# Gated blocks behind three products only, x tiles and taps asked for sooner, tile 0's merge and convolution norm spread over the last steps

**Profile.** One profiled execution on the slowest core, in us unless ns is written; L12 is line 12 of the kernel. 1 busy time (PEld: TensorE's weight loads), 2 busy tenths in 40 slices (PEclk: granted clock), 3 DMA queues, 4 the chain that ended last, 5 costly groups with the idle time before them and its releaser, 6 DMA issues.

```text
span 2452.3 us, 41414 instructions; the slowest of 8 cores (2428.7 to 2452.3 us)
## 1 busy us (share of the span) xinstructions
PE 2305.0 (94%) x14356; PEld 1156.1 (47%) x14356; DVE 1183.8 (48%) x1905; ACT 868.9 (35%) x1185; POOL 449.9 (18%) x512
## 2 busy tenths in 40 slices
PE   6979999999998885899999999999999999999997
PEld 3545555556665543344344444444444444444443
DVE  4545565555655564644534534534534534531522
ACT  3545565555655554323123123123123123121120
POOL 0111121111110000001231231231231231220122
PEclk8989999999999997999999999999999999999999
DMA  6665586676786634879874674574574574464461
GB/s 207 82 110 109 121 150 126 136 140 139 162 148 166 208 127 139 298 221 212 225 266 155 190 257 163 185 259 166 183 259 164 180 261 171 137 257 145 137 218 67
DMA packets 151449, 431.94 MB, mean 176 GB/s; under 512 B 43584, under 2 KB 76352, under 8 KB 122048
## 3 DMA queue, kind: packets, MB, share of 16 engines
q1 hardware_dynamic: 135664, 379.12, 47.7%
q0 software_dynamic: 15584, 50.17, 14.3%
HBM read 421.22 MB, written 70.05 MB: 200 GB/s over the span
## 4 chain that ended last, share of the span: by engine, by line
PE 81%; DMA 5%; DVE 4%; issue 4%; ACT 3%; POOL 1%; SPq 1%; DVEq 0%; POOLq 0%; ACTq 0%
PE pst L377 80%; DMA sb_xT<-xt 1%; ACT sb_F L722 1%; DMA sb_W<-w2b 1%; DMA sb_stg<-xt 1%; ACT L722 1%; SPq L1572 1%; DVE sb_F L1117 1%; DMA sb_W<-w 1%; DMA sb_T<-tabb 1%; POOL sb_E L1412 1%; DVE sb_on L1000 1%; PE pst L486 1%; DVE sb_q L1006 1%; DVE sb_R L1006 0%
## 5 line engine op out<-in xcount | busy, mean ns | idle before, releaser
L377 PE MATMUL pst<-sb_xT,sb_W 128*128 128x512 bf16 x2560 | 598.8, 384 | 36.3 <-DMA sb_W<-w2b 25.9
L377 PE MATMUL pst<-sb_hT,sb_W 128*128 128x512 bf16 x2816 | 610.1, 379 | 0.0
L377 PEld LDWEIGHTS pst<-sb_hT,sb_W 128*128 128x128 bf16 x2816 | 275.5, 98 | 332.3
L722 ACT ACTIVATE sb_q<-pst 128x512 f32<-128x512 f32 x296 | 176.1, 596 | 689.2 <-PE pst L377 658.5
L377 PEld LDWEIGHTS pst<-sb_xT,sb_W 128*128 128x128 bf16 x2560 | 250.3, 99 | 337.7 <-issue 54.7
L377 PE MATMUL pst<-sb_W,sb_xT 128*128 128x256 bf16 (+1 forms) x2272 | 354.6, 312 | 41.1 <-DVE sb_u L1006 23.2
L377 PE MATMUL pst<-sb_W,sb_actb 128*128 128x512 bf16 x1408 | 310.4, 382 | 13.6 <-DVE sb_actb L1000 9.0
L1000 DVE TENSOR_TENSOR sb_actb<-sb_q,pst 128x512 bf16<-128x512 f32 x176 | 121.0, 688 | 384.8 <-PE pst L377 361.4
L377 PEld LDWEIGHTS pst<-sb_W,sb_xT 128*128 128x128 bf16 x2272 | 219.9, 99 | 146.4 <-issue 53.0
L377 PEld LDWEIGHTS pst<-sb_W,sb_actb 128*128 128x128 bf16 x1408 | 137.8, 98 | 185.0 <-issue 23.1
L1499 POOL TENSOR_TENSOR sb_st<-sb_st,sb_pp 128x1 f32<-128x1 f32 x64 | 66.8, 1044 | 749.4 <-DVE sb_st L1003 749.4
(11 more groups left out here) (119 smaller groups left out, 2173.8 us busy)
## 6 DMA issues: line engine op xcount, KB each, us to landing
sb_W<-w2b SPq DMA_DIRECT2D x202, 1024.0 KB, 6.9
sb_T<-tabb SPq DMA_DIRECT2D x64, 632.0 KB, 8.3
w2b<-w POOLq DMA_DIRECT2D x38, 512.0 KB, 9.9
ys<-sb_y SPq DMA_DIRECT2D x64, 256.0 KB, 9.1
sb_cpre<-ys SPq DMA_DIRECT2D x32, 512.0 KB, 7.8
sb_R<-x SPq DMA_DIRECT2D x8, 2048.0 KB, 9.5
out<-sb_R SPq DMA_DIRECT2D x31, 512.0 KB, 5.4
sb_W<-w2b SPq DMA_DIRECT2D x14, 768.0 KB, 4.2
```

The source lines that it names most:

```text
L377: i = pe.matmul(o, lhsT=l, rhs=r, start=s0, stop=s1)
L722: return act.activation(out=out, in_=in_, func=func, **kw)
```

**Old kernel.**

- time, median of 3 runs: 2454.89 us (2453.21 to 2765.13)
- profiled execution: its time, and its span on the slowest core: 2453.97 us, 2452.3 us
- TensorE matmul (PE) busy: 2305.0 us, 94%
- VectorE (DVE) busy: 1183.8 us, 48%
- ScalarE (ACT) busy: 868.9 us, 35%
- GpSimd (POOL) busy: 449.9 us, 18%
- chain that ended last, by engine: PE 81%, DMA 5%, DVE 4%, issue 4%, ACT 3%
- DMA, share of 16 engines: hardware queue 47.7%, software queue 14.3%

**Reference program.**

```python
proj = h @ w_in                       # (4096, 1024) @ (1024, 8192) on each core
q_in, f_logit, i_in, o_gate, glu_v, glu_g, gate_a, gate_b = split(proj)
f = lb + (1 - lb) * sigmoid(f_logit); k = 1 - f; g = log f
q = silu(q_in) * 128 ** -0.5
o = hgrn2_recurrence(q, k, i_in, g)   # 8 heads, 128x128 state, chunks of 64 frames
o = rms_norm(o) * silu(o_gate)
y_a = o @ w_hg_out
u = glu_v * sigmoid(glu_g)
u = silu(layer_norm(causal_depthwise_conv(u, 31 taps)))
y_b = u @ w_conv_out
mixed = sigmoid(gate_a) * y_a + sigmoid(gate_b) * y_b
h = layer_norm(ALPHA * h + mixed @ w_out)
ffn_g, ffn_u = split(h @ w_ffn_in)    # 2816 hidden columns each
h = layer_norm(ALPHA * h + (silu(ffn_g) * ffn_u) @ w_ffn_out)
```

**Patch.** Gated blocks now stand only behind the f, q and A products, six in each of steps 1 to 5 and five in each later step, and none in step 0; convolutions stand behind outputs, v, q and A, at most one at each point. X tiles have a table of their own for when they are issued. Taps for G + 2 are issued with conv G, ahead of the store of G - 1. The half-merges of tile 0 and its shifts, squares and norms go by tables over steps 28 to 31, and four half-merges after the last step alternate between two pairs of banks. Weights 12 to 15 are issued ahead of R(1) and the last store. `out_gate` waits for the outputs and `out_square` for `out_gate`, where it was the other way round; the logarithms of `decays` stand ahead of `out_square`. The second FFN product waits for its hidden blocks in three parts. Blocks 25 and 26 of the weights are cast through memory. In step 0 og's product goes to banks 4 and 5.

```diff
+HALF_AT = {(28, AT_Q): 0, (28, AT_A): 1, (29, AT_F): 2, (29, AT_G): 3, (30, AT_F): 4, (30, AT_A): 5, (31, AT_F): 6,
+           (31, AT_A): 7}
+
+SHIFT_AT = {(28, AT_F): (0, 1), (28, AT_Q): (2, 3), (28, AT_A): (4, 5), (28, AT_V): (6, 7)}
+NORM_AT = {(30, AT_F): (0,), (30, AT_Q): (1, 2), (30, AT_A): (3,), (31, AT_F): (4,), (31, AT_Q): (5, 6), (31, AT_A): (7,)}
+
+X_AT = {1: ((3, 0, 4), (3, 1, 5), (4, 0, 7), (4, 1, 9)), 2: ((5, 0, 11), (5, 1, 13)), 3: ((6, 0, 17), (6, 1, 19)),
+        4: ((7, 0, 23), (7, 1, 25))}
...
     for s in range(NSTEP + 1):
-        first, last = done, min(len(runs), int(4 + (len(runs) - 4) * (s + 1) / CLAST))
-        glu.append(min(done, 4 * NBLK))
+        glu.append(g)
+        ng = min(4 * NBLK, 4 + 6 * s if s < 6 else 34 + 5 * (s - 5)) - g
+        nc = max(0, min(4 * CG, 8 * (s - 5) // 3 if s < 18 else 32 + 16 * (s - 17) // 5)) - c
+        blocks = {AT_F: min(ng, 2), AT_Q: min(max(0, ng - 2), ng // 2 - 1), AT_A: min(max(0, ng - 2), (ng - 1) // 2)}
+        convs = {AT_O: nc > 0, AT_V: nc > 1, AT_Q: nc > 2, AT_A: nc > 3}
...
-                pe.wait_ge(o_silu, s + 1)
+                if s:
+                    pe.wait_ge(o_silu, s + 1)
+                else:
+                    pe.wait_ge(q_silu, 1)
...
+            merge_67(8)
+            merge_23(9)
             keys(NSTEP)
-            merge_67(8)
+            merge_67(10)
             state_terms(NSTEP)
-            merge_67(9)
+            merge_23(11)
             outputs(NSTEP)
-            merge_67(10)
             squares(NSTEP)
...
                     ps = bank(f2_res, 8 * i + groups_of(i).index((tb, nb)) + 1)
-                    pe.wait_ge(f1_act, NFF * i + NFF)
                     for g in range(3):
+                        pe.wait_ge(f1_act, NFF * i + min(8 * g + 8, NFF))
...
             def out_square(s):
-                act.wait_ge(pe_o, s)
+                act.wait_ge(ot_done, s)
...
             def out_gate(s):
-                dve.wait_ge(o_sq, s)
+                dve.wait_ge(pe_o, s)
...
-                if s == 30:
-                    for j in range(8):
-                        conv_norm(0, j)
...
-                for d in range(8, 28, 2):
-                    if 0 < s and glu_before[s] <= d < glu_before[s + 1]:
-                        pool.wait_ge(glu_u, d - 3)
-                        x_half(d // 4 + 1, d % 4 // 2)
+                for tile, k, after in X_AT.get(s, ()):
+                    pool.wait_ge(glu_u, after)
+                    x_half(tile, k)
...
+            for b in (25, 26):
+                for k in range(2):
+                    cast(b, k)
...
                         if G + 2 < 4 * CG:
                             taps(G + 2)
-                        sp.wait_ge(*y_copied(G))
-                        dma(bass.AP(ys_h, G * CG * S, [[128, 128], [4 * S, 4], [1, 128]]), yst[G % 3][:]
-                            ).then_inc(d_y[G % 3], 16)
+                        if G:
+                            store_y(G - 1)
...
-            store_on(NSTEP)
-            load_R(1)
-            some(range(12, 18))
+            store_on(NSTEP - 1)
+            some(range(12, 16))
+            load_R(1)
+            store_on(NSTEP)
+            some(range(16, 18))
```

More of the change, by code:

```diff
@@ L40 @@
 W1NTH = {4: 1, 10: 1, 7: 2, 2: 1, 6: 2, 9: 1, 5: 2, 3: 1, 11: 2}
-AT_F, AT_Q, AT_A, AT_O, AT_V = range(5)
+AT_F, AT_Q, AT_A, AT_O, AT_V, AT_G = range(6)
 OFF = 16
-def c_plan():
[L50 to L61, removed]
-    for s in range(NSTEP + 1):
-        first, last = done, min(len(runs), int(4 + (len(runs) - 4) * (s + 1) / CLAST))
-        glu.append(min(done, 4 * NBLK))
+HALF_AT = {(28, AT_Q): 0, (28, AT_A): 1, (29, AT_F): 2, (29, AT_G): 3, (30, AT_F): 4, (30, AT_A): 5, (31, AT_F): 6,
+           (31, AT_A): 7}
@@ new lines @@
+SHIFT_AT = {(28, AT_F): (0, 1), (28, AT_Q): (2, 3), (28, AT_A): (4, 5), (28, AT_V): (6, 7)}
+NORM_AT = {(30, AT_F): (0,), (30, AT_Q): (1, 2), (30, AT_A): (3,), (31, AT_F): (4,), (31, AT_Q): (5, 6), (31, AT_A): (7,)}
+X_AT = {1: ((3, 0, 4), (3, 1, 5), (4, 0, 7), (4, 1, 9)), 2: ((5, 0, 11), (5, 1, 13)), 3: ((6, 0, 17), (6, 1, 19)),
+        4: ((7, 0, 23), (7, 1, 25))}
+def c_plan():
+    units, behind, glu, g, c = [], [], [], 4, 0
+    for s in range(NSTEP + 1):
+        glu.append(g)
[3 more added lines that the diff above has]
+        convs = {AT_O: nc > 0, AT_V: nc > 1, AT_Q: nc > 2, AT_A: nc > 3}
@@ L65, in c_plan @@
         behind.append([])
-        for part in (0, 0, 0, 0, 1) if s == 0 else (0.2, 0.4, 0.6, 0.8, 1):
+        for at in range(5):
             a = len(units)
-            while done < int(first + (last - first) * part + 1e-6):
-                units += runs[done]
-                done += 1
+            for _ in range(blocks.get(at, 0)):
+                assert g % NBLK or g < 2 * NBLK or c >= CG * (g // NBLK - 1)
+                units.append(("g", g // NBLK, g % NBLK))
+                g += 1
+            for _ in range(convs.get(at, 0)):
+                assert g >= (NBLK * (c // CG + 1) if c < 3 * CG else 112 if c < 56 else 128)
+                units.append(("c", c))
+                c += 1
@@ L71, in c_plan @@
             behind[-1].append(range(a, len(units)))
+    assert (g, c) == (4 * NBLK, 4 * CG)
     return units, behind, glu
@@ L276, in build_nc @@
         d_os, d_on, d_xT2, d_pp, d_id, d_tab, d_lnt = [sem("d_" + n) for n in "os on xT2 pp id tab lnt".split()]
-        d_cast = {0: sem("d_cast0"), 9: sem("d_cast9")}
+        d_cast = {g: sem(f"d_cast{g}") for g in (0, 9, 25)}
         d_cp = [sem(f"d_cp{q}") for q in range(4)]
@@ L294, in add @@
                 prev = [m for m, o in enumerate(loads) if o["slot"] == i]
-                direct = b >= NCAST and b not in seen
+                direct = NCAST <= b < 25 and b not in seen
                 seen.add(b)
@@ L460, in tensor_program @@
                         i.then_inc(done, 1)
-            pe.wait_ge(q_silu, 1)
+            pe.wait_ge(glu_u, 4)
             for kq in range(4):
                 pe.wait_ge(w1_cast, kq + 1)
-                i = products([(H1[:, h * 512:(h + 1) * 512], Woi[:, kc, h * 128:(h + 1) * 128],
+                i = products([(H2[:, h * 512:(h + 1) * 512], Woi[:, kc, h * 128:(h + 1) * 128],
                                xT[:, 0, kc, :], kc == 0, kc == 7) for h in range(2) for kc in (2 * kq, 2 * kq + 1)])
@@ L483, in keys @@
                     pe.wait_ge(r_ln, s - 1)
+                else:
+                    pe.wait_ge(o_silu, 1)
                 for h in range(2):
@@ L568, in merge_67, with merge_23, half_at @@
                     pe.wait_ge(*y_copied(4 * CG - 2))
[L569 to L572, removed]
+                elif n == 3:
                     pe.wait_ge(cv_mean, 1)
                     pe.wait_ge(cv_var, 1)
+                else:
+                    pe.wait_ge(gate, min(n, 9))
+                    pe.wait_ge(branch, min(n, 9))
                 merge_half(n, one(6), one(7))
+            def merge_23(n):
+                if n == 9:
+                    pe.wait_ge(v_copy, NSTEP)
+                else:
+                    pe.wait_ge(gate, n - 1)
+                    pe.wait_ge(branch, n - 1)
+                merge_half(n, one(2), one(3))
+            def half_at(s, at):
+                if (s, at) in HALF_AT:
+                    merge_67(HALF_AT[s, at])
             for s in range(1, NSTEP):
@@ L586, in tensor_program @@
                 run_units(s, AT_F)
+                half_at(s, AT_F)
                 pe.wait_ge(v_copy, s)
@@ L589, in tensor_program @@
                 run_units(s, AT_Q)
[L590 to L593, removed]
+                half_at(s, AT_Q)
                 if s == 29:
@@ L601, in tensor_program @@
                         products([(ps, ones1024[:], src[:, j, :], j == 0, j == 7) for j in range(8)]).then_inc(pe_ls, 1)
+                keys(s)
+                run_units(s, AT_A)
+                half_at(s, AT_A)
                 state_terms(s)
@@ L640, in merge_ring @@
                 merge_half(n, bank(gate, n + 1), bank(branch, n + 1))
-            for n in (11, 12, 13):
+            for n in (12, 13):
                 merge_ring(n)
@@ L787, in decays, with exponentials @@
                        ).then_inc(f_ln, 1)
+            def exponentials(s):
                 act.wait_ge(pe_v, s + 1)
@@ L838, in conv_mean, with half_at @@
                 ac(cmean[:], ps, AF.Copy).then_inc(cv_mean, 1)
+            def half_at(s, at):
+                if (s, at) in HALF_AT:
+                    merge_gate(HALF_AT[s, at], one(6))
+                for j in SHIFT_AT.get((s, at), ()):
+                    if j == 0:
+                        act.wait_ge(pe_v, 24)
+                    conv_square(0, j, mixed[:, j, :])
+                for j in NORM_AT.get((s, at), ()):
+                    conv_silu(0, j)
             for s in range(NSTEP):
@@ L858, in scalar_program @@
                     conv_mean(0, one(6))
[L859 to L863, removed]
-                decays(s)
```

(88 more changed lines are left out.)

33 lines of the change are left out of this document (9 added, 24 removed).

**Outcome.** The kernel now needs 4.6% less time.

The changed kernel takes 2347.5 and 2352.4 us where the kernel before takes 2453.2 and 2454.9 us: the ratio is 0.954 (95% interval 0.941 to 0.968), about 105 us less.

What follows compares the result with a forecast made beforehand. The matrix engine, busy 94% of the span, bounds the kernel; only its waits and slow clock can be regained. Gains 34 + 5 + 10 + 9 + 2 + 8 + 2 = 70 us, less 12 charged: 2455 - 58 = 2397 us, range 2372 to 2427.

Steps and rivals of the forecast that it cites:

- slow clock: Matmuls between 950 and 990 us, granted clock 0.76: shorter idle gives about 5 us more.
- waits for merge weights, exponentials, long tap wait at the end of the first stage: 250 us from 780 on: weights 25.9, exponentials 11.2, one tap wait 7.4; 34 of 44.5 us taken as gained.
- the other waits for taps: Waits for taps apart from the one of 7.4 us at the first stage's end: 2 us gained.
- waits for x tiles: Early steps, 15.4 us: no gated block in step 0 and tiles asked for sooner take back 10 us.
- waits for gated blocks: 28.3 us in 15 places: in pairs behind three products they should lose a third, 9 us.
- second FFN product: Waits 9.0 us in 8 places for hidden blocks; beginning with blocks long ready gives 8 us.
- direct loads against casts: Two casts through memory give 2 of the 4.6 us waited for direct loads.
- The row with 17.4 us of work at clock 0.76: Profile row between 950 and 990 us; shorter idle there was to give about 5 us.
- The charge of 12 us: Loss of 12 us: scalar and vector chains uncovered at later products, and tile 7 wanted soon after it is asked for.
- tile 7: X tile that six blocks a step want soon after it is asked for; part of the 12 us charged.
- the chain from values to keys: Strongest opposing case: uncovered behind output and v products, 3 us new waiting in each of 27 steps (81 us), about 2466 us.

**Why the prediction was right in direction and too small.**

The forecast was 2397 us (2372 to 2427), 58 us less; the kernel takes 2347.5 to 2352.4 us, about 105 us less. The direction was right, the size half of what was measured.

The main cause of the outcome is that TensorE no longer waits: all its waits together fell from 135.4 to 47.0 us, and slow clock behind them gave another 18.7 us (busy time 2305.0 to 2286.2 us for the same matmuls). 57.4 us of it lie in steps 0 to 27, for which the forecast had 21 us ahead of its charge (x tiles 10, gated blocks 9, taps 2); 49.2 us lie between step 27 and tile 0's output product, for which it had 39 (one tap wait of step 27 among them); nothing is left of 10 us in the second stage. What failed is the size of the terms for gated blocks and for slow clock above all, and some waits that it put at nothing.

| step of the prediction | forecast gain, us | measured, us |
|---|---|---|
| waits for merge weights, exponentials, long tap wait at the end of the first stage | 34 of 44.5 | exponentials 11.2 of 11.2; weights 25.9 gone there, 13.5 come back behind the output product |
| the other waits for taps | 2 of 3.1 | all taps together 10.5 to 4.6 |
| slow clock | 5 | 18.7: 10.7 in steps 0 to 27, 8.3 in the last steps, -0.2 after |
| waits for x tiles | 10 | 15.4 |
| waits for gated blocks | 9 of 28.3 | 27.6 |
| waits for keys (`sb_K` 4.9) and for `sb_q` (4.2 and 3.1) | not in the sum | 11.8 of 12.2 |
| second FFN product | 8 | 9.0, but 2.2 of new waits for weights |
| direct loads against casts | 2 | 4.6, but the casts cost 7.6 net |
| new waits | -12 | -10.7 in all rows that rose (squares 3.0, casts of first-stage weights 2.1, updates of the state 1.9, five smaller), besides the weights above |

**The waits for gated blocks were mis-sized.** The prediction took a third of them as gained, for blocks in pairs behind three products. They fell from 28.3 to 0.7 us. 6.5 us of them was one wait in step 0, which the change takes away by having no block there. The other 14 stood in one place, behind the f product: a block behind the v product of the step before was read late in that step, by ScalarE behind the roots of the outputs' norm and by VectorE behind the queries, keys and norm (at 366.34 us in one step, where its bank was wanted 2 us sooner). The change moves both readings ahead of these, and the prediction passed over that line. It could have been seen: the trace of before names VectorE's `sb_u` as what ended the wait, and its timeline shows the norm just ahead.

**Place and reading order act together.** In the kernel before, the early reading alone gave 3 to 4 us: waits for gated blocks fell from 28.3 to 10.0 us, but those for taps and x rose by 14.6. The new plan with its x table alone gave 8 to 10 us: a convolution behind v was then read late, and its bank was waited for 19.6 us. Both together gave 2408.3 to 2413.5 us, some 45 us less, and left 0.5 us of such waits; step 27 ended 45.5 us sooner, against 17.7 and 6.8 for each alone. That is most of the 57.4 us. The plan is not the only partner, though: in the changed kernel with the old plan put back, where the early reading, the x table, the sooner taps and the new gating order stay, step 27 still starts 42 us sooner than before, no wait for x is left, and the time is 13 us over the control (the changed kernel with 32 untransposed copies). So the early reading pays once the waits for x and taps that would take its place are gone; which of those other parts does it alone was not run. What the remaining 12 us at step 27 owe to the taps, to the order of gating and squares, and to the kernels' own spread of up to 10 us there, is open. The old plan and the old reading together, put back in the changed kernel, cost 99 us: with its order of logarithms, gating and squares a late reading costs 72.9 us of waits.

**The clock was mis-sized for the same reason.** The prediction counted slow matmuls only behind the one long idle near 970 us. But behind a wait of 2.05 us in the middle of dense work the next 8 matmuls took 3.39 us instead of 1.89. Eight waits of 2.0 to 2.4 us for gated blocks stood there before; behind four of them the granted clock was 0.79 over 8 us, about 1.7 us lost each, behind the other four 1.00. Over steps 0 to 27 it was 0.97 before and is 0.99 now; in the last steps it went from 0.87 to 0.98. The row with 17.4 us of work at clock 0.76, for which the forecast took 5 us, was a small part of this.

**The end of the first stage was right for the weights and in part for the norm.** With the weights again issued behind the last store and the 2 MB of x, the kernel is at least 20 us slower (2372.8 to 2379.3 against 2350.7 to 2352.7 us), with 38.8 us of waits for weights ahead of the output product. With the convolution norm bunched again it is 16.5 us slower, so spreading it pays as the forecast said. But the bunch brings back waits for squares, roots and exponentials, 2.5 us of the last, and neither the 10.9 us for exponentials nor the 4.9 us for keys of the kernel before; what took those away is open, and the new place of the half-merges is an untested candidate.

**The second stage gave its gains back.** The forecast of 8 + 2 us there was met by the waits it named (9.0 and 4.6 us are gone), yet the stretch from the output product to the end lasts 1445.3 us against 1445.0: TensorE waits 15.9 us in it before and after. The four casts of weight blocks 25 and 26 run at just the time when the merge weights of tile 1 are loaded. With these blocks loaded directly again, the wait for those weights fell from 14.3 to 0.4 us, DMA moved 313 instead of 210 GB/s in those 35 us, and the kernel took 2343.7 and 2344.9 us, 7.6 us less. The prediction had counted this part as a gain of 2 us; it is a loss of 8.

**The charge of 12 us** for uncovered chains was about right in size (10.7 us) and wrong in kind: tile 7 is never waited for, and the waits in the chain from values to keys hardly rise (2.9 to 3.6 us); the largest are 3.0 us for squares, 2.1 for casts of first-stage weights and 1.9 for the state. The 15.7 us for weights in the second stage come on top and were not in the charge.

**What to carry to other kernels.**

When a product waits for a bank, look not only at where the work stands on the matrix engine but at what its reader has ahead of it in its own program. And ask what the next wait in line is: moving the work and moving the reading were worth 8 to 10 and 3 to 4 us apart and 45 together, because each alone left or uncovered another wait. Price a wait of 2 us amid dense matmuls with slow ones behind it, here 1.7 us more in half of the cases. And before moving a bulk copy to a new time, look at which loads are in flight then.

**What the hardware showed that was not expected.**

- A wait of 2.05 us between dense products was followed by 8 matmuls in 3.39 us instead of 1.89. Of eight such waits in the kernel before, four were followed by 8 us at a granted clock of 0.79 and four by 8 us at 1.00. The Trainium skill (TensorE: Matmul & The Clock Gate, Part 1) names two levels, 1.2 and 2.4 GHz; the trace agrees in that these matmuls take about twice the time.
- Four casts of 512 KB each from memory to memory held the DMA engines at a share of 1.00 while the rate fell to 210 GB/s, from 313 without them; the casts took 34.8 us to land in the median, and a load of 2 MB beside them 17.0 us, 12.0 without them.
- In the kernel before, reading the unit behind v earlier on ScalarE cost 50 table loads of 1283 ns (131 instead of 81), when a gated block was that unit, and none when a convolution was.
